# A streaming encoder layer on eight cores: the first norm's factor moved behind the input projection, and GpSimd writing the blocks that feed the MLP

## The chip, the cores and the metric

The kernel runs on the 8 cores of one Trainium2 chip. No core talks to another: each takes half of one of the four prompts and two of the sixteen sample streams. The time is device microseconds (us) of the slowest core, median of several runs.

## The reference, cut to what matters

One layer and a last norm. `x` is 1024 channels wide; `w_in` gives 1536 columns, split into pool channels `a`, `u` and `v` of 512 each.

```python
h = rmsnorm(x, norm1_g)                  # y = x * rsqrt(mean(x*x) + EPS) * g
z = h @ w_in                             # (tokens, 1536) = [a | u | v]
a, u, v = z[..., :512], gelu(z[..., 512:1024]), gelu(z[..., 1024:])
d = trailing_means(a, windows 2, 4, 8, 16) - a
pool_out = einsum('btgc,gce->btge', d, pool_w) * pool_scale
gmlp_out = u * (masked_ws @ v + gmlp_b)  # over 128 tokens, 4 heads
x = x + concat([pool_out, gmlp_out]) @ w_out
f = rmsnorm(x, norm2_g) @ w_up           # 1024 -> 4096
x = x + square(relu(f)) @ w_down         # 4096 -> 1024
y = rmsnorm(x, normf_g)
```

Beside `y` it returns the last 15 rows of `a` of each stream and `v` of the sample streams.

## The kernel before, in words

Each core has 33 blocks of 128 tokens, in 11 tiles of three blocks (`NT = 3`, `NS = 11`, `TOK = 384`). A block `t` of `x` lies in one of nine slots of `X` (tokens on partitions, float32). The order of all work is written out by hand as one list of steps, `TL`. Each engine walks it and issues its share of every step, with semaphore waits, so each engine works in the order of the list.

The steps that matter, for tile `g`, block `t` or pass `j`:

- `sq1`, `ch1`: ScalarE sums the squares of a block, VectorE makes the reciprocal root by Newton steps for three blocks (11 short operations). The same for the last norm is `sqf`, `chf`; `apf` applies it and `ys` stores `y`, `xl` loads the next block into that slot.
- `ap1`: VectorE writes x times factor times gain as bf16 into one of four buffers `HB`. `trp1`: eight 128x128 transposes on TensorE into a PSUM bank, copied by ScalarE to `HT` (channels on partitions).
- `wi` (m = 0 to 7): `a` and `u` transposed, eight matmuls of 384 columns each from `WIN` and `HT`; ScalarE copies `a` to `A` or does gelu into `UT`. `v` (n = 0 to 2): eight matmuls of 512 columns, gelu on ScalarE into `V`.
- `pl`: trailing means of one group on VectorE (one to four additions of shifted rows, then `DT`). `gm`, `mx`: the mixing matmuls, then two VectorE operations (`GT`, `MIXT`). `wo`: `w_out`, added to `x` by VectorE.
- `ap2`, `trp2`: as `ap1` and `trp1` for the second norm, to `H2T`; here the factor is already left out and is applied when the product of `w_down` is added (`down_add`). `sq2`, `va2` make that factor.
- `up` (32 per tile): eight matmuls of 384 columns, relu by ScalarE, square by VectorE into `ST`. `dn`: `w_down`, 24 matmuls of 512 columns a step, eight steps a tile.

Tiles 0 and 1 go through the MLP as a pair (`pup`, `pdn`, in `pair_mid`). From then on `period(j)` interleaves the MLP of tile `j` with the front (`wi` to `wo`) of tile `j + 1`; period 2 does 24 of its `up` steps ahead of that front.

MLP weights pass through `RING`, five slots of 1 MB. The first 16 loads (`rl`) come from the float32 weights in HBM, issued by GpSimd's queue, which converts them; `st` writes each back as bf16 to `scr`, and later passes load from there on SyncE's queue. PSUM banks are taken in turn: the k-th step that takes one waits for the evacuation of the one eight before it (`take`).

Of the kernel before, what the change touches and what calls it, by code (L numbers as in the profile page):

```python
# [131 lines left out]
def period(j):  # L132

    f = j + 1
    front = f < NS
    b = 3 * j
    base = (j - 1) * 16
    s = []
    if j == 2:
        s += [("up", 2, m) for m in range(4)] + [("rl", base + 5), ("sq1", 9), ("sq1", 10), ("sq1", 11), ("up", 2, 4), ("ch1", 3), ("up", 2, 5), ("ap1", 9),  # L140
                                                 ("up", 2, 6), ("ap1", 10), ("up", 2, 7), ("trp1", 9), ("rl", base + 6), ("up", 2, 8),
                                                 ("ap1", 11), ("up", 2, 9), ("trp1", 10), ("up", 2, 10), ("up", 2, 11), ("trp1", 11)]
        s += [("up", 2, m) for m in range(12, 24)]
        s.insert(s.index(("up", 2, 12)), ("rl", base + 7))
        s.insert(s.index(("up", 2, 16)), ("rl", base + 8))
        s.insert(s.index(("up", 2, 20)), ("rl", base + 9))
        s += [("rl", base + 10)]
        u0 = 24
    else:
        u0 = 0  # L150
    if front:
        s += [("sqf", t) for t in range(b - 3, b)] + [("wi", f, 0), ("wi", f, 1), ("pl", f, 0), ("wi", f, 2), ("chf", j - 1), ("pl", f, 1),
                                                      ("wi", f, 3), ("pl", f, 2)]
# [10 lines left out]
        if b + 6 < NB:
            s += [("sq1", b + 6)]
        s += [("up", j, u0 + 6), ("up", j, u0 + 7), ("rl", base + u0 // 4 + 6)]
        if b + 6 < NB:
            s += [("sq1", b + 7), ("sq1", b + 8)]
        for n in range(NT):
            s += [("wo", f, n, 0), ("wo", f, n, 1), ("ap2", 3 * f + n), ("sq2", 3 * f + n)]  # L170
            if n == 1 and b + 6 < NB:
                s += [("ch1", j + 2), ("ap1", b + 6)]
        m0 = u0 + 8
    else:
        s += [("sqf", t) for t in range(b - 3, b)] + [("up", j, 0), ("chf", j - 1), ("up", j, 1)]
        for n in range(NT):
            s += [("up", j, 2 + n), ("apf", b - 3 + n), ("ys", b - 3 + n)]
# [3 lines left out]
    extra, late = {}, {}
    if front:
        if u0 == 0:
            t0 = 3 * f
# [1046 lines left out]
```

## Time and profile before

| | |
|---|---|
| median of 3 runs | 1311.78 us (1310.43 to 1311.84) |
| profiled execution | 1311.11 us |
| its span, first to last instruction | 1309.5 us (slowest core; the eight have 1304.6 to 1309.5) |
| busy, slowest core | TensorE 96%, VectorE 42%, ScalarE 32%, GpSimd 4% |
| mean granted TensorE clock of the cores | 0.985 to 0.989 of full speed |

The profiled execution is 1.6 us longer than its span; sums over the trace are taken against 1311.11. Busy shares are averages over stages of different kinds.

### The profile page before, as it was taken

What the parts mean: (1) busy time and instruction counts of PE and PEld (TensorE: products, weight loads), DVE (VectorE), ACT (ScalarE), POOL (GpSimd) and SP (SyncE); (2) the same over time, 40 slices, a digit from 0 to 9 for tenths busy, and PEclk for the clock granted to TensorE, in tenths of its full rate; (3) what the DMA queues carried; (4) which work ended last, traced back from release to release, by engine and by line L of the source; (5) the groups of instructions that cost most, each with busy time, mean ns of one, the idle gap of its engine ahead of it and who ended that gap; (6) DMA issues with size and microseconds to landing.
All of it is one profiled execution on the core that took longest, in us unless ns stands there. A gap on an engine that the chain in (4) does not pass through costs nothing.

```text
span 1309.5 us, 20587 instructions; the slowest of 8 cores (1304.6 to 1309.5 us)
## 1 busy us (share of the span) xinstructions
PE 1257.5 (96%) x7188; PEld 681.5 (52%) x7248; DVE 551.7 (42%) x1237; ACT 418.4 (32%) x778; POOL 54.8 (4%) x105
## 2 busy tenths in 40 slices
PE   8889999993999999999999999999999999899997
PEld 4545555552544555555456455545645554464554
DVE  4673643342371651372165146217415612730413
ACT  4433322132531451244045024314503521240322
POOL 5000000000000000000000000000000000100000
PEclk9999999996999999999999999999999999999999
DMA  9997559936355445455654545565454555745752
GB/s 191 190 248 160 118 122 176 225 107 183 130 162 193 160 162 193 161 178 183 215 180 142 198 157 167 195 209 174 146 208 151 171 193 193 124 161 193 250 212 85
DMA packets 38567, 228.07 MB, mean 174 GB/s; under 512 B 5089, under 2 KB 5345, under 8 KB 15938
## 3 DMA queue, kind: packets, MB, share of 16 engines
q1 hardware_dynamic: 23762, 169.62, 37.4%
q0 software_dynamic: 14128, 56.27, 20.2%
q8 instruction: 61, 1.00, 0.3%
q10 hardware_dynamic: 576, 0.85, 0.2%
q14 instruction: 40, 0.33, 0.1%
HBM read 214.47 MB, written 34.43 MB: 190 GB/s over the span
## 4 chain that ended last, share of the span: by engine, by line
PE 87%; DVE 5%; DMA 4%; issue 3%; ACT 1%; POOL 0%; DVEq 0%; ACTq 0%; POOLq 0%
PE ps L560 27%; PE ps L573 27%; PE ps L526 8%; PE ps L476 6%; PE ps L537 6%; PE ps L549 5%; PE ps L489 3%; DMA CST<-consts 2%; PE ps L446 2%; PE ps L589 2%; DVE PQ L902 2%; DMA X<-xall 1%; DMA yall<-X 1%; DVE X L993 1%; PE ps L507 0%
## 5 line engine op out<-in xcount | busy, mean ns | idle before, releaser
L560 PE MATMUL ps<-H2T,RING 128*128 128x384 bf16 x2304 | 387.9, 327 | 0.0
L573 PE MATMUL ps<-RING,ST 128*128 128x512 bf16 x1597 | 351.4, 379 | 1.8
L560 PEld LDWEIGHTS ps<-H2T,RING 128*128 128x128 bf16 x2304 | 224.1, 98 | 145.8 <-issue 2.4
L573 PEld LDWEIGHTS ps<-RING,ST 128*128 128x128 bf16 x1632 | 159.4, 98 | 190.3
L609 ACT ACTIVATE JUNK<-X 128x1024 bf16<-128x1024 f32 (+2 forms) x104 | 106.4, 1023 | 441.3 <-DVE X L809 311.3
L809 DVE SCALAR_TENSOR_TENSOR X<-ps,RS,X 128x512 f32<-128x512 f32 (+1 forms) x103 | 76.5, 745 | 353.1 <-PE ps L573 306.1
L732 ACT ACTIVATE ST<-ps 128x384 bf16<-128x384 f32 x288 | 139.2, 493 | 189.1 <-PE ps L560 188.8
L972 DVE TENSOR_TENSOR ST<-ST 128x384 bf16<-128x384 bf16 x288 | 101.8, 357 | 200.7 <-ACT ST L732 199.6
L476 PE MATMUL ps<-HT,WIN 128*128 128x384 bf16 x640 | 106.6, 326 | 0.0
L537 PE MATMUL ps<-H2T,RING 128*128 128x384 bf16 x512 | 84.5, 326 | 0.0
L476 PEld LDWEIGHTS ps<-HT,WIN 128*128 128x128 bf16 x640 | 62.4, 98 | 41.4
L549 PE MATMUL ps<-RING,ST 128*128 128x512 bf16 x374 | 82.5, 379 | 0.5
L537 PEld LDWEIGHTS ps<-H2T,RING 128*128 128x128 bf16 x512 | 50.0, 98 | 33.2
L446 PE MATMUL ps<-IDB,HB 128*128 128x128 bf16 x528 | 41.0, 222 | 25.5 <-DVE HB L860 25.4
L526 PE MATMUL ps<-WOUT,DT 128*128 128x512 bf16 x229 | 59.4, 379 | 3.1 <-DVE GT L942 1.6
L526 PE MATMUL ps<-WOUT,MIXT 128*128 128x512 bf16 x240 | 61.6, 379 | 0.0
L724 ACT ACTIVATE ST<-ps 128x384 bf16<-128x384 f32 x64 | 31.4, 490 | 91.8 <-PE ps L537 91.8
L549 PEld LDWEIGHTS ps<-RING,ST 128*128 128x128 bf16 x384 | 37.5, 98 | 44.0
L962 DVE TENSOR_TENSOR X<-ps,X 128x512 f32<-128x512 f32 x66 | 44.8, 687 | 29.2 <-PE ps L526 29.2
L489 PE MATMUL ps<-WIN,HT 128*128 128x512 bf16 (+1 forms) x264 | 54.3, 360 | 2.2 <-DMA WIN<-w_in 1.5
L446 PEld LDWEIGHTS ps<-IDB,HB 128*128 128x128 bf16 x528 | 35.3, 99 | 37.4 <-issue 29.2
L1089 POOL DMA_DIRECT2D yall<-X x30 | 16.1, 535 | 917.8 <-DVE X L993 917.3
(128 smaller groups left out, 745.9 us busy)
## 6 DMA issues: line engine op xcount, KB each, us to landing
RING<-scr SPq DMA_DIRECT2D x144, 1024.0 KB, 5.0
scr<-RING SPq DMA_DIRECT2D x16, 1024.0 KB, 12.2
X<-xall POOLq DMA_DIRECT2D x31, 512.0 KB, 8.3
yall<-X POOLq DMA_DIRECT2D x30, 512.0 KB, 4.2
RING<-w_up POOLq DMA_DIRECT2D x8, 1024.0 KB, 13.2
RING<-w_down POOLq DMA_DIRECT2D x8, 1024.0 KB, 13.4
WIN<-w_in POOLq DMA_DIRECT2D x6, 512.0 KB, 21.5
X<-xall SPq DMA_DIRECT2D x2, 512.0 KB, 7.1
```

What stands on the lines that cost most here:

```text
L446: ins = x.transpose(out=o[:, c * 128:(c + 1) * 128], in_=hbuf(f"ap{kind}", t)[:, c * 128:(c + 1) * 128], identity=IDB[:])
L476: ins = x.matmul(o[:, 0:TOK], lhsT=WINC[:, m // 4, (m % 4) // 2, c, (m % 2) * 128:(m % 2) * 128 + 128], rhs=ht(g)[:, c, :], start=(c == 0) ...
L489: ins = x.matmul(o[:, h0 * 256:h1 * 256].rearrange("p (h c) -> p h c", c=256), lhsT=ht(g)[:, c, n * 128:(n + 1) * 128], rhs=WINV[:, h0:h1, ...
L526: ins = x.matmul(o, lhsT=part("DT" if c < 4 else "MIXT", g)[:, c % 4, n * 128:(n + 1) * 128], rhs=WOUT[:, hh, c, :], start=(c == 0), stop= ...
L537: ins = x.matmul(o[:, 0:TOK], lhsT=RING[seq % NRING][:, kk, m4 * 128:(m4 + 1) * 128], rhs=H2T[i][:, kk, :], start=(kk == 0), stop=(kk == 7))
L549: ins = x.matmul(o, lhsT=ST[:, b0 + kk, n * 128:(n + 1) * 128], rhs=RING[seq % NRING][:, kk, :], start=(kk == 0), stop=(kk == 7))
L560: ins = x.matmul(o[:, 0:TOK], lhsT=RING[seq % NRING][:, kk, (m % 4) * 128:(m % 4) * 128 + 128], rhs=H2T[j % 2][:, kk, :], start=(kk == 0), ...
L573: ins = x.matmul(o, lhsT=ST[:, kg * 8 + kk, n * 128:(n + 1) * 128], rhs=RING[seq % NRING][:, kk, :], start=(kg == 0 and kk == 0), stop=(kg ...
L609: x.activation(out=JUNK[0:p, 0:width], in_=src, func=AF.Square, accum_out=SS[kind][0:p, t:t + 1]).then_inc(*A_SQ.hit(*key))
L732: x.activation(out=ST[:, m, :], in_=bank(st)[:, 0:TOK], func=AF.Relu).then_inc(*A_RE.hit(j, m))
L809: return x.scalar_tensor_tensor(out=xb(t)[:, c0:c1], in0=ps_, scalar=RS["2"][:, t % 9:t % 9 + 1], in1=xb(t)[:, c0:c1], op0=ALU.mult, op1=A ...
L972: x.tensor_tensor(out=ST[:, m, :], in0=ST[:, m, :], in1=ST[:, m, :], op=ALU.mult).then_inc(*D_ST.hit(j, m))
```

## The change

From tile 3 (`XG = 3`) on, tiles have no `ap1` and `trp1`. The host passes `x` a second time, laid out by channels (`xt`); a step `xt` on GpSimd's queue loads a tile of it, converting to bf16, straight into `HT`. The gain of the norm is multiplied into `WIN` on the chip once: 24 pieces of 256 KB of `w_in` are loaded again as float32 (`wsl`, on ScalarE's queue, into three staging buffers that lie in `HT`), and VectorE writes each piece times the gain (`ws`). These stand between the steps of the pair's MLP: piece i is loaded behind step 2i and multiplied behind step 2i+5 of 68. The factor of each token is applied to the products: for `v`, where tokens are on partitions, as the `scale` of the gelu on ScalarE; for `a` and `u`, where they are on columns, VectorE multiplies the bank by `R1`, a table of the factors on all partitions, which goes through HBM (`r1s` stores 3 per partition, `r1l` loads them broadcast). `a` goes to `A` that way, `u` into two buffers `UF` and then through the gelu on ScalarE. The `ap2` of these tiles moves from VectorE to GpSimd. The order of `period` is also changed: `v` comes ahead of `wi`, `chf`, `apf` and `ys` come behind `wo` (in period 2, among its first 24 `up` steps), ten `up` steps instead of eight stand ahead of `wo`, and `sq1`, `ch1`, `r1s`, `r1l` of the next tile stand in the `dn` steps.

```diff
+    steps = [k for k in range(at, len(s)) if s[k][0] in ("pup", "pdn")]
+    into = {}
+    for i in range(NWS):
+        into.setdefault(steps[2 * i], []).append(("wsl", i))
+        into.setdefault(steps[2 * i + 5], []).append(("ws", i))
+    s = s[:at] + [x for k in range(at, len(s)) for x in [s[k]] + into.get(k, [])] + [("xt", 3)]
     s += [("pdn", 1, 3, 1, n) for n in range(NT)] + [("rl", 20)]
...
+        own = {0: [("sqf", te), ("sqf", te + 1), ("sqf", te + 2)], 1: [("chf", j - 1)], 2: [("apf", te), ("ys", te)], 4: [("apf", te + 1), ("ys", te + 1)],
+               6: [("apf", te + 2), ("ys", te + 2)], 7: [("xl", tn), ("xl", tn + 1), ("xl", tn + 2)],
+               10: [("sq1", 9)], 11: [("sq1", 10)], 12: [("sq1", 11)], 14: [("ch1", 3)], 17: [("r1s", 3)], 20: [("r1l", 3)]}
...
+        s += [("v", f, 0), ("v", f, 1), ("v", f, 2)] + ([("vc",)] if f == LAST else [])
+        if j > 2:
+            s += [("sqf", te), ("sqf", te + 1), ("sqf", te + 2)]
+        s += [("wi", f, 0), ("wi", f, 1), ("pl", f, 0), ("wi", f, 2), ("pl", f, 1), ("wi", f, 3), ("wi", f, 4), ("pl", f, 2), ("wi", f, 5),
+              ("wi", f, 6), ("wi", f, 7), ("pl", f, 3), ("ah", f)]
+        s += [("xt", f + 1)] if more else [("so",)]
...
+        if j > 2:
+            s += [("up", j, 8), ("up", j, 9)]
...
 # TensorE: what the products of a tile wait for
+                if g < XG:
+                    e.wait_ge(A_HT, 1, g * NT + n)
+                else:
+                    e.wait_ge(XT, g)
+                    e.wait_ge(D_WS, NWS - 1)
...
 # ScalarE
+                elif k == "wsl":
+                    p, h, q = ws_piece(st[1])
+                    e.wait_ge(P_WI, 2, 7)
+                    e.wait_ge(P_V, 2, NT - 1)
+                    if st[1] >= NSTG:
+                        e.wait_ge(D_WS, st[1] - NSTG)
+                    x.dma_start(out=STG[:, st[1] % NSTG, :], in_=w_in[p, h][:, q * 512:q * 512 + 512]).then_inc(*WL[st[1] % NSTG].hit(st[1]))
+                elif k == "r1l":
+                    g = st[1]
+                    e.wait_ge(R1S, g)
...
+                    if m >= 4:
+                        e.wait_ge(D_UF, g, m - 4)
+                        e.wait_ge(D_MX, g - 1, m - 4)
+                        x.activation(out=UT[:, m - 4, :], in_=UF[m % 2], func=AF.Gelu_apprx_tanh).then_inc(*A_U.hit(g, m - 4))
...
 # VectorE
+                elif k == "ws":
+                    i = st[1]
+                    p, h, q = ws_piece(i)
+                    e.wait_ge(LD["g1c"], 0)
+                    e.wait_ge(WL[i % NSTG], i)
+                    x.tensor_tensor(out=WIN[:, p, h * 2048 + q * 512:h * 2048 + q * 512 + 512].rearrange("p (k c) -> p k c", k=2),
+                                    in0=STG[:, i % NSTG, :].rearrange("p (k c) -> p k c", k=2),
+                                    in1=G1C[:, 2 * q:2 * q + 2].unsqueeze(2).to_broadcast([128, 2, 256]), op=ALU.mult).then_inc(*D_WS.hit(i))
...
+                        ins = x.tensor_tensor(out=A[:, m, 16:16 + nf * 128].rearrange("p (n t) -> p n t", n=nf),
+                                              in0=bank(st)[:, 0:nf * 128].rearrange("p (n t) -> p n t", n=nf), in1=R1V[:, 0:nf, :], op=ALU.mult)
...
 # GpSimd
+                elif k == "ap2" and st[1] >= 3 * XG:
+                    t = st[1]
+                    e.wait_ge(LD["g2"], 0)
+                    e.wait_ge(D_WO, grp(t), t % NT, 1)
+                    hb_free(e, st)
+                    x.tensor_tensor(out=hbuf(*st)[:], in0=xb(t), in1=G2B[:], op=ALU.mult).then_inc(*G_HB.hit(*st))
+                elif k == "xt":
+                    g = st[1]
+                    e.wait_ge(P_WI, g - 1, 7)
+                    e.wait_ge(P_V, g - 1, NT - 1)
+                    if g == XG:
+                        e.wait_ge(D_WS, NWS - 1)
+                    x.dma_start(out=HT[:], in_=xt[g]).then_inc(*XT.hit(g))
```

TensorE at the start of period 2, before. `ps<-H2T,RING` are its `up` steps (eight matmuls each), `ps<-IDB,HB` the transposes of one block, `ps<-HT,WIN` are `wi`, `ps<-WIN,HT` are `v`:

```order
L560 MATMUL ps<-H2T,RING 128x384 x64
L446 MATMUL ps<-IDB,HB 128x128 x8
L560 MATMUL ps<-H2T,RING 128x384 x16
L446 MATMUL ps<-IDB,HB 128x128 x8
L560 MATMUL ps<-H2T,RING 128x384 x16
L446 MATMUL ps<-IDB,HB 128x128 x8
L560 MATMUL ps<-H2T,RING 128x384 x96
L476 MATMUL ps<-HT,WIN 128x384 x64
L489 MATMUL ps<-WIN,HT 128x512 x24
```

And now, where its 24 `up` steps follow the last steps of the pair's `w_down` in one row:

```order
L584 MATMUL ps<-H2T,RING 128x384 x192
L513 MATMUL ps<-WIN,HT 128x512 x24
L500 MATMUL ps<-HT,WIN 128x384 x64
L584 MATMUL ps<-H2T,RING 128x384 x16
L531 MATMUL ps<-WSMT,V 128x128 x12
L584 MATMUL ps<-H2T,RING 128x384 x48
```

The three groups of transposes ahead of the eighth, tenth and twelfth step are gone, and `v` stands ahead of `wi`.

GpSimd's queue around the same place, now (`yall<-X` is `ys`, `X<-xall` is `xl`, `HT<-xt` is `xt`, `HB<-X,G2B` is `ap2`):

```order
L1186 DMA yall<-X 128x1024 [waits d_y] x3
L1117 DMA X<-xall 128x1024 [waits ys0]
L1117 DMA X<-xall 128x1024 [waits ys1]
L1117 DMA X<-xall 128x1024 [waits ys2]
L1178 DMA HT<-xt 128x3072 [waits p_wi,p_v,d_ws]
L1186 DMA yall<-X 128x1024 [waits d_y] x3
L1117 DMA X<-xall 128x1024 [waits ys3]
L1117 DMA X<-xall 128x1024 [waits ys4]
L1117 DMA X<-xall 128x1024 [waits ys5]
L1178 DMA HT<-xt 128x3072 [waits p_wi,p_v]
L1171 TENSOR_TENSOR HB<-X,G2B 128x1024 [waits ld_g2,d_wo,p_tr]
```

The load of tile 3's `HT` is new and stands behind three loads of `X` that each wait for a store.

VectorE in the pair's MLP, now (`WIN<-HT,G1C` is `ws`, `X<-ps,RS,X` an addition of `pdn`, `ST<-ST` a square of `pup`):

```order
L898 TENSOR_TENSOR WIN<-HT,G1C 128x512
L860 SCALAR_TENSOR_TENSOR X<-ps,RS,X 128x512 x2
L898 TENSOR_TENSOR WIN<-HT,G1C 128x512
L1052 TENSOR_TENSOR ST<-ST 128x384 x2
L898 TENSOR_TENSOR WIN<-HT,G1C 128x512
L1052 TENSOR_TENSOR ST<-ST 128x384 x2
L898 TENSOR_TENSOR WIN<-HT,G1C 128x512
```

One piece now stands behind every two steps, in front of the work of the next step.

## Rows read from the trace of the kernel before

**Rows 1.** The page, busy time of each engine over the span.

```profile
PE 1257.5 (96%) x7188; PEld 681.5 (52%) x7248; DVE 551.7 (42%) x1237; ACT 418.4 (32%) x778; POOL 54.8 (4%) x105
```

**Rows 2.** Stretches: us, PE, PEld, DVE, ACT, POOL busy, PEclk, DMA share, GB/s.

```profile
220.00:349.00 129.00, 107.86 (x612) 59.30 (x615) 44.53 (x99) 35.32 (x65) 4.25 (x8) 0.91 0.62 168
...
655.97:768.30 112.33, 112.07 (x641) 60.47 (x644) 46.58 (x104) 36.36 (x68) 3.20 (x6) 1.00 0.51 178
...
1105.30:1219.82 114.52, 110.88 (x616) 59.07 (x620) 43.13 (x104) 31.54 (x67) 4.33 (x7) 1.00 0.57 164
```

**Rows 3.** Waits of TensorE: engine, line, releaser, us in total, times, longest.

```profile
PE ps L446 <- DVE HB L860: 25.4, 6, 20.9
...
PE ps L507 <- DVE V L932: 3.4, 1, 3.4
```

**Rows 4.** The chain that ended last, inside one period: start, us, what.

```profile
695.58 0.45 PE ps L446 x8
696.03 2.60 PE ps L560 x16
```

**Rows 5.** The same chain at the start of period 2.

```profile
294.24 9.93 DMA yall<-X
304.74 11.33 DMA X<-xall
...
325.01 5.12 PE ps L560 x16
...
349.23 3.91 PE ps L476 x24
```

**Rows 6.** TensorE in order of time, 290 to 350 us.

```profile
292.50 10.56 PE L560 MATMUL ps<-H2T,RING 128*128 128x384 bf16 x64
324.00 1.01 PE L446 MATMUL ps<-IDB,HB 128*128 128x128 bf16 x8 [20.93 <-DVE HB L860]
```

**Rows 7.** Stretches of 1 us, columns as in rows 2.

```profile
306.00:307.00 1.00, 0.00 (x0) 0.00 (x0) 0.00 (x0) 0.00 (x0) 0.00 (x0) 0.56 0.87 221
```

**Rows 8.** ScalarE in order of time, same place.

```profile
316.26 1.06 ACT L609 ACTIVATE JUNK<-X 128x1024 bf16<-128x1024 f32 x1 [2.09 <-DMA X<-xall]
```

**Rows 9.** GpSimd in order of time: two issues of weight loads, the last load of X.

```profile
198.53 0.53 POOL L1036 DMA_DIRECT2D RING<-w_down  x1 [9.49 <-PE ps L549]
208.89 0.53 POOL L1036 DMA_DIRECT2D RING<-w_up  x1 [9.83 <-PE ps L549]
...
308.01 0.53 POOL L1033 DMA_DIRECT2D X<-xall  x1 [2.73 <-DMA yall<-X]
```

**Rows 10.** DMA, 200 to 220 us: queue packets, MB, share; issues, KB, us to landing.

```profile
q0 software_dynamic: 278, 2.03, 73.0%
q1 hardware_dynamic: 209, 1.57, 20.3%
...
scr<-RING SPq DMA_DIRECT2D x2, 1024.0 KB, 13.1
```

**Rows 11.** Stretches of 1 us in that phase, columns as in rows 2.

```profile
204.00:205.00 1.00, 1.00 (x6) 0.49 (x5) 0.03 (x1) 0.00 (x0) 0.00 (x0) 1.00 0.93 123
...
209.00:210.00 1.00, 1.00 (x8) 0.61 (x7) 0.21 (x1) 0.26 (x1) 0.42 (x1) 1.00 0.99 401
```

**Rows 12.** VectorE, one period (655.97 to 768.30 us): groups, busy, mean ns, idle.

```profile
L972 DVE TENSOR_TENSOR ST<-ST 128x384 bf16<-128x384 bf16 x32 | 11.3, 357 | 19.0 <-ACT ST L732 18.9
...
L860 DVE SCALAR_TENSOR_TENSOR HB<-X,RS,G1B 128x1024 bf16<-128x1024 f32 x3 | 3.8, 1281 | 0.2 <-DVE RS L771 0.2
...
L867 DVE TENSOR_TENSOR HB<-X,G2B 128x1024 bf16<-128x1024 f32 x3 | 3.7, 1225 | 0.5 <-DVE X L962 0.3
L902 DVE TENSOR_TENSOR PQ<-A 128x399 f32<-128x399 f32 x4 | 2.3, 573 | 2.0 <-ACT A L692 1.8 <-DVE DT L918 0.2
...
L942 DVE TENSOR_TENSOR GT<-ps,BB 128x384 f32<-128x384 f32 x4 | 2.2, 549 | 0.0
```

**Rows 13.** The page, DMA issues: count, KB each, median us to landing.

```profile
yall<-X ACTq DMA_DIRECT2D x3, 256.0 KB, 2.7
```

**Rows 14.** DMA issues, 160 to 180 us, columns as in rows 13.

```profile
scr<-RING SPq DMA_DIRECT2D x1, 1024.0 KB, 3.8
```

More of the change, by code:

```diff
@@ L134, in period @@
     f = j + 1
-    front = f < NS
+    front, more = f < NS, j + 2 < NS
     b = 3 * j
     base = (j - 1) * 16
-    s = []
+    te, tf, tn = b - 3, b + 3, b + 6
+    s, extra, late = [], {}, {}
+    u0 = 24 if j == 2 else 0
     if j == 2:
[L140 to L148, printed above, removed]
-    else:
-        u0 = 0
@@ L164, in period @@
[L164 to L177, printed above, removed]
+            s += [("up", j, 2 + n), ("apf", te + n), ("ys", te + n)]
@@ L180, in period @@
         m0 = 5
[L181 to L184, printed above, removed]
-            extra = {8: [("va2", t0)], 9: [("trp2", t0), ("va2", t0 + 1)], 11: [("trp2", t0 + 1), ("va2", t0 + 2)], 13: [("trp2", t0 + 2)]}
-            if b + 6 < NB:
-                extra.update({16: [("ap1", b + 7)], 18: [("trp1", b + 6), ("ap1", b + 8)], 20: [("trp1", b + 7)], 22: [("trp1", b + 8)]})
-        else:
-            s += [("va2", 3 * f + n) for n in range(NT)]
-            late = {(0, 1): [("trp2", 3 * f)], (0, 2): [("trp2", 3 * f + 1)], (0, 3): [("trp2", 3 * f + 2), ("ap1", b + 7)],
-                    (1, 0): [("ap1", b + 8), ("trp1", b + 6)], (1, 1): [("trp1", b + 7)], (1, 2): [("trp1", b + 8)]}
     for m in range(m0, 32):
@@ L267, in build_nc @@
         G1B = sb("G1B", [128, D], F32)
+        G1C = sb("G1C", [128, 8], F32)
+        R1 = sb("R1", [128, 128, NT], F32)
+        R1V = R1[:].rearrange("q p n -> q n p")
+        UF = [G1B[:, j * TOK:j * TOK + TOK] for j in range(2)]
         G2B = sb("G2B", [128, D], F32)
@@ L442, in pe_program @@
                     e.wait_ge(D_SET, "id")
-                    e.wait_ge(D_HB, f"ap{kind}", t)
+                    e.wait_ge(G_HB if kind == 2 and t >= 3 * XG else D_HB, f"ap{kind}", t)
                     o = take(st, (A_HT, (kind, t))).bitcast(BF16)
@@ L473, in pe_program @@
                         ht_ready(g, n)
-                    o = take(st, (A_A, (g, m)) if m < 4 else (A_U, (g, m - 4)))
+                    if g < XG:
+                        o = take(st, (A_A, (g, m)) if m < 4 else (A_U, (g, m - 4)))
+                    else:
+                        o = take(st, (D_A, (g, m)) if m < 4 else (D_UF, (g, m - 4)))
                     for c in range(8):
@@ L689, in act_program @@
                             e.wait_ge(D_AH, g - 1)
[L690 to L693 removed]
+                        x.activation(out=A[:, m, 16:16 + TOK], in_=bank(st)[:, 0:TOK], func=AF.Copy).then_inc(*A_A.hit(g, m))
                     else:
@@ L887, in dve_program @@
                         e.wait_ge(D_C, "now")
[L888 removed]
+                    e.wait_ge(A_A if g < XG else D_A, g, q)
                     if g == 0:
@@ L976, in dve_program @@
                     e.wait_ge(P_DN, "p", *st[1:])
-                    e.wait_ge(D_HB, "ap2", t)
+                    e.wait_ge(G_HB if t >= 3 * XG else D_HB, "ap2", t)
                     if c > 0:
```

156 lines of the change are left out of this document (109 added, 47 removed).

## The prediction

> **What bounds the kernel now.** I read the busy shares first: TensorE is busy 1257.5 of 1309.5 us, no other engine over 42% [rows 1]. Then the stretches: in a period of the middle TensorE is busy 112.07 of 112.33 us, at the full clock; VectorE works 46.6 us of it and ScalarE 36.4 [rows 2]. So in the seven even periods only TensorE's own work counts, and work on the others is free as long as it is in time. Two stretches are not full: 220 to 349 us (107.86 of 129) and the last tile's front (110.88 of 114.52). The waits of TensorE name both holes: 20.9 us at once, in front of a transpose, for VectorE's `HB`, and 3.4 us in front of `gm`, for VectorE's copy of `V` [rows 3].
>
> The first hole in the chain: the store of block 1 takes 9.93 us, the load into its slot 11.33 us [rows 5]; then `sq1`, `ch1`, `ap1`. ScalarE starts the square of block 10 at 316.26 after waiting for its load [rows 8], and TensorE, which had begun its `up` steps at 292.50 and run eight of them, stands from 303.07 to 324.00 [rows 6]. From 306 us on the granted clock falls to half [rows 7], and the first 16 matmuls of the `up` steps afterwards take 5.12 us where 16 take 2.60 at full clock [rows 5, 4]. `wi` begins at 349.23 [rows 5].
>
> **The change part by part.**
>
> *Transposes.* Tiles 3 to 10 lose 24 steps `trp1` on TensorE. One costs 0.45 us in the chain [rows 4]. The three of tile 3 lie in the first hole and are counted there. 21 x 0.45 = 9.45 us, all on the path.
>
> *The first hole.* The 24 `up` steps of period 2 now follow one another: 292.50 + 24 x 1.30 (16 matmuls, two steps, take 2.60 [rows 4]) = 323.7 us, where `v` may begin if `HT` is loaded. That is 25.5 us ahead of 349.23. What is late next is the new load of `HT`. It stands on GpSimd's queue behind the last load of `X`, issued at 308.01 [rows 9], so it starts at about 308.6 and its bytes come behind those of the `X` loads, which land at about 316 [rows 8]. It moves 0.79 MB and converts. The nearest rows are the converting weight loads: 2.03 MB took 73.0% of the DMA engines for 20 us, so 7.2 us per MB [rows 10], here 5.7 us. 316 + 5.7 = 321.7 if nothing else moves; now TensorE does not stop, so one ring load of 1 MB more starts every 5.2 us, and two of them may share the time. A ring load takes 20.3% x 20 / 1.57 = 2.6 us of the engines per MB [rows 10]. With none of them in the way the load is in time (323.7), with two and a late end it lands at about 331. I take 326.5, one of the two ahead and about 2 us of latency and shares lost. `v` begins at 326.5 and the part is worth 349.2 - 326.5 = 22.7 us (25.5 to 15.7; at the low end another 2.5 us goes to the half clock, 5.12 against 2.60, since the clock fell about 3 us into the hole of before). ScalarE now waits for blocks 9 to 11 among its relus; TensorE is eight banks ahead of it, and step 20 needs relu 12, done at about 318.0 against a start at 318.5. It just fits, and up to 2 us of lateness lie inside the wait for `HT`.
>
> *The last tile.* The copy of `V` comes ahead of `wi` now, so the 3.4 us go. Instead VectorE must empty eight banks of `wi` and begins 5.2 us later, as `v` goes first. Stepping through its queue with the durations of VectorE's groups [rows 12] (0.55 for a bank, 0.57 for each shifted addition, the last tile's a little longer), `mx` ends about 30.1 us after the start of the front; `wo` could begin at 29.3, and the banks of `gm` hold `up` up by some tenths. That leaves 1.4 us: a gain of 2.0 (0 to 3.4).
>
> *Rescaling the weights.* 24 pieces, 6.3 MB, are loaded between 187 and 265 us, and VectorE does 24 multiplications of 128x512 (about 0.65 us each, by the 0.55 for 384 columns): 16 us on an engine that is busy a third of that time, so free. The loads are not: in this phase the queues already take 73.0 + 20.3% of the DMA engines, and a plain store of 1 MB takes 13.1 us beside the converting loads [rows 10]. A piece is wanted at VectorE five steps after its issue, 6.5 us in `up` steps (5 x 1.3). Alone 256 KB take 2.7 us [rows 13]. The store of 1 MB beside the converting loads takes 13.1 us, one with the engines to itself 3.8 [rows 14]; stretched as much, a piece takes 9.3 us. Three pieces are in flight, so that is 3.1 us per piece, against 2.6 wanted behind two `up` steps and 3.4 behind two `pdn` steps. About 13 pieces lie in `up` steps: 13 x 0.5 = 6.5 us late. Not stretched, it costs nothing; if a piece took as long as the whole store, 4.4 us per piece would make 13 x 1.8 + 11 x 1.0 = 34 us, less the 10 us that TensorE's eight banks can cover: 24. I take a loss of 5.0 us, near the middle row (0 to 24).
>
> *`a` and `u` over VectorE.* 8 multiplications per tile from PSUM with a table from SBUF: nearest row `GT<-ps,BB`, 549 ns [rows 12], 4.4 us; less three `ap1` (1281 ns) and three `ap2` (1225 ns), 7.5 us. VectorE has less work than before, and ScalarE loses seven operations. In the order: `wi` ends 15.6 us after the start of the front, VectorE ends `pl` at about 20.8 and `mx` at 27.1, `wo` begins at 29.3. Covered by 2.2 us. If the table's stride doubled the time of the eight, `mx` would end at 31.6: 2.3 us lost a period.
>
> *`ap2` on GpSimd.* No row shows a computation on GpSimd. On VectorE it takes 1225 ns. The third block is ready 11.2 us after `wo` begins and its transposes stand at about 17.7, with all three in turn from 4.3 us on: up to 4.5 us apiece nothing waits. I take nothing, since the bound is 3.7 times VectorE's duration. The Trainium skill (GPSIMD Engine Reference, Performance versus the Vector engine) has GpSimd at about twice VectorE's time for two inputs; by it one `ap2` would take an estimated 2.4 us and the sum stays as it is. No run shows it yet.
>
> *Sum.* 9.45 + 22.7 + 2.0 - 5.0 = 29.2 us. 1311.1 (the profiled execution, 0.7 under the median) - 29.2 = 1281.9.
>
> **The rivals.**
>
> *`HT` comes late enough for the clock to fall* (wait of 5 us and more). For it: 292 to 331 us would be a stretch with 1 MB of ring loads every 5.2 us beside six blocks of `X` and `y`. Against: the queue of ring loads is at most two deep. Worth 22.7 - 13.2 = 9.5 less: 1291. Chance 0.12.
>
> *VectorE or GpSimd misses `wo` or `trp2` in each period.* 8 x 2.3 = 18 us less: 1300. For it: only 2.2 us of cover; against: no two-input operation of such a shape takes over 0.57 us [rows 12]. Chance 0.10.
>
> *The pieces come one per converting load, and the kernel is slower.* At 204 us, with a store outstanding behind a converting load, the engines are 93% busy and move 123 GB/s, hardly more than the converting load alone (1 MB per 7.2 us is 146); at 209 us they move 401 [rows 11]. So the store may have had next to nothing until the other was through. A piece that is served once per converting load comes every 10.4 us (198.53 to 208.89 [rows 9]). 24 x 10.4 = 250 us instead of 77, VectorE stands in front of each, `ps` banks and squares wait behind it, and the time is 1282 + 5 + 173 - 5 = about 1455. Less is enough: it turns the result at (77 + 34 + 5) / 24 = 4.8 us per piece. Against: once TensorE stops, so do the converting loads, and the pieces get the engines. That puts a loss of 10 to 20 us nearer than 170. The Trainium skill (DMA: Bandwidth & Descriptors, queue arbitration) says that an engine takes whole packets of many descriptors from one ring before it turns to the next; the 123 and 401 GB/s agree with that, though no row isolates it. Chance of ending slower: 0.10. A loss here of 15 to 20 us, still faster, at 1295: 0.05.
>
> *The change moves no time*, since a new wait eats the hole: 0.03.
>
> My forecast, 1272 to 1291: 0.60.
>
> **How the numbers follow.** The best case is 9.45 + 25.5 + 3.4 = 38.4: 1272.7. The range must leave out no more than 2 in 10: forecast 0.60, late `HT` 0.12, the loss at the weights 0.05 and the lighter half of the missed `wo` 0.05 make 0.82, which reaches to 1300. So 1272 to 1300. 0.2%, 2.6 us, is about what a measurement of this kernel can tell. Faster: 0.60 + 0.12 + 0.10 + 0.05 = 0.87. Same 0.03, slower 0.10.
>
> **What would show it.** The page: transposes x336 where there were x528. The middle period 110.98 us (112.33 - 3 x 0.45) with TensorE full; more means a missed `wo` or `trp2`, and the waits would name `HB` or `MIXT`. At the start of period 2 a wait of some 3 us for `HT<-xt`, or none, or over 5 with the clock down behind it. Between 187 and 265 us waits of VectorE for `HT<-w_in`: under 1 us each is harmless, and the wait of TensorE for VectorE there should stay near 5 us in total; over 34 and the kernel is slower. GpSimd's `HB<-X,G2B` below 4.5 us. What would make the forecast wrong first is the rescaling phase, the one place where the change adds traffic to full DMA engines.

## The result: slower by 0.33%, where 2.2% faster was forecast

The changed kernel took 1316.11 us (median of 17 runs, from 1312.63), the kernel before 1311.54 in the same runs; the ratio is 1.0033, with a 95% interval of 1.0026 to 1.0041. Runs in which one die was disturbed are left out of this ratio and of those below, while the times are medians of all runs. The forecast was 1282 us, with 1272 to 1300 as its range. The profiled execution spans 1313.0 us, 3.5 more than the one of before. Its page has fewer matmuls (6996 for 7188 [rows 1]; the 192 missing ones are 24 steps of eight transposes) and fewer operations of ScalarE, more of GpSimd:

```profile
PE 1254.0 (96%) x6996; PEld 671.3 (51%) x7056; DVE 545.2 (42%) x1285; ACT 382.8 (29%) x714; POOL 116.0 (9%) x137
```

A middle period, and the front of the last tile up to where `wo` can begin (columns as in rows 2):

```profile
665.94:776.93 110.99, 110.73 (x616) 59.08 (x620) 44.36 (x106) 32.58 (x60) 10.85 (x10) 1.00 0.63 190
...
1109.90:1138.55 28.65, 27.73 (x167) 15.54 (x166) 19.73 (x55) 10.77 (x21) 2.77 (x4) 1.00 0.38 85
```

112.33 [rows 2] has become 110.99, as forecast (110.98), with TensorE full. So the loss sits ahead of the middle. TensorE in order of time through the phase in which the weights are rescaled (`ps<-H2T,RING` of line 561 are `pup`, `ps<-RING,ST` `pdn`, line 584 `up` of period 2; in brackets the idle time before):

```profile
208.45 14.46 PE L561 MATMUL ps<-H2T,RING 128*128 128x384 bf16 x88
226.12 2.76 PE L561 MATMUL ps<-H2T,RING 128*128 128x384 bf16 x16 [3.21 <-ACT ST L775]
235.29 5.46 PE L561 MATMUL ps<-H2T,RING 128*128 128x384 bf16 x24 [6.41 <-ACT ST L775]
243.58 5.12 PE L573 MATMUL ps<-RING,ST 128*128 128x512 bf16 x23 [2.83 <-DVE ST L1052]
249.35 15.70 PE L573 MATMUL ps<-RING,ST 128*128 128x512 bf16 x71 [0.65 <-DVE ST L1052]
264.88 2.76 PE L561 MATMUL ps<-H2T,RING 128*128 128x384 bf16 x16
270.72 9.26 PE L561 MATMUL ps<-H2T,RING 128*128 128x384 bf16 x56 [3.08 <-DVE X L860]
282.15 10.94 PE L561 MATMUL ps<-H2T,RING 128*128 128x384 bf16 x56 [2.17 <-ACT ST L775]
...
314.99 27.46 PE L584 MATMUL ps<-H2T,RING 128*128 128x384 bf16 x168
```

The six waits add up to 18.35 us; most of the other 4 went to matmuls at a lower clock just after them (the granted clock was 0.83 of full between 220 and 240 us and 0.91 between 280 and 300; in the kernel before it was 1.00 in both). Period 2 begins at 314.99 where it began at 292.50 [rows 6]: 22.5 us late. Who was late is read from ScalarE in the same stretch. The rows of the DMA issue are requests of pieces, `ST<-ps` are relus of `pup`:

```profile
214.81 0.34 ACTq L714 DMA_DIRECT2D HT<-w_in  x1
215.24 0.87 ACT L775 ACTIVATE ST<-ps 128x384 bf16<-128x384 f32 x2 [4.69 <-PE ps L561]
225.06 0.33 ACTq L714 DMA_DIRECT2D HT<-w_in  x1
225.49 0.87 ACT L775 ACTIVATE ST<-ps 128x384 bf16<-128x384 f32 x2 [9.37 <-DVE WIN L898]
234.22 0.33 ACTq L714 DMA_DIRECT2D HT<-w_in  x1
234.66 0.87 ACT L775 ACTIVATE ST<-ps 128x384 bf16<-128x384 f32 x2 [8.29 <-DVE WIN L898]
```

and from VectorE, the multiplications of the pieces:

```profile
214.04 0.69 DVE L898 TENSOR_TENSOR WIN<-HT,G1C 128x512 bf16<-128x512 f32 x1 [4.50 <-DMA HT<-w_in]
224.28 0.69 DVE L898 TENSOR_TENSOR WIN<-HT,G1C 128x512 bf16<-128x512 f32 x1 [8.09 <-DMA HT<-w_in]
233.45 0.69 DVE L898 TENSOR_TENSOR WIN<-HT,G1C 128x512 bf16<-128x512 f32 x1 [7.01 <-DMA HT<-w_in]
```

A piece lands late; VectorE stands; ScalarE's next request waits for the buffer that VectorE has not freed; ScalarE's relus stand behind that request; TensorE has no bank. The totals (waits, whole span) and the landing times (DMA issues 200 to 220 us, then the page):

```profile
DVE WIN L898 <- DMA HT<-w_in: 42.4, 10, 8.1
ACT ST L775 <- DVE WIN L898: 35.3, 10, 9.4
...
PE ps L561 <- ACT ST L775: 11.8, 3, 6.4
```

```profile
HT<-w_in ACTq DMA_DIRECT2D x4, 256.0 KB, 21.3
...
HT<-w_in ACTq DMA_DIRECT2D x24, 256.0 KB, 10.1
```

The second place is the start of period 2, on TensorE:

```profile
346.46 5.74 PE L584 MATMUL ps<-H2T,RING 128*128 128x384 bf16 x24 [4.00 <-ACT ST L783]
353.76 5.34 PE L513 MATMUL ps<-WIN,HT 128*128 128x512 bf16 x24 [1.57 <-DMA HT<-xt]
358.94 2.76 PE L500 MATMUL ps<-HT,WIN 128*128 128x384 bf16 x16
363.04 7.96 PE L500 MATMUL ps<-HT,WIN 128*128 128x384 bf16 x48 [1.33 <-ACT ST L783]
...
375.56 0.33 PE L531 MATMUL ps<-WSMT,V 128*128 128x128 bf16 x3 [1.80 <-DVE A L908]
...
379.47 0.48 PE L531 MATMUL ps<-WSMT,V 128*128 128x128 bf16 x3 [3.00 <-DVE G1B L921]
...
391.04 0.81 PE L550 MATMUL ps<-WOUT,DT 128*128 128x512 bf16 x3 [0.64 <-DVE MIXT L1036]
```

and on ScalarE. `JUNK<-X` are the squares of blocks 9 to 11, `rrow<-RS` stores the factors, `R<-rrow` loads the table:

```profile
344.79 1.06 ACT L633 ACTIVATE JUNK<-X 128x1024 bf16<-128x1024 f32 x1 [5.11 <-DMA X<-xall]
...
350.00 0.33 ACTq L719 DMA_DIRECT2D rrow<-RS  x1
...
361.97 0.33 ACTq L725 DMA_DIRECT2D R<-rrow  x1
362.40 1.25 ACT L783 ACTIVATE ST<-ps 128x384 bf16<-128x384 f32 x3 [10.72 <-DMA rrow<-RS]
```

In the kernel before, that stretch ends with this row:

```profile
376.89 0.81 PE L526 MATMUL ps<-WOUT,DT 128*128 128x512 bf16 x3 [1.01 <-DVE MIXT L954]
```

From the period's start to `wo` of tile 3 it took 84.4 us before (292.50 [rows 6] to 376.89) and takes 76.05 now: a gain of 8.3. The chain of waits shows why it is no more: the store of 1.5 KB took 11.90 us and the load of the table 7.37, one after the other, and `a` waits for both:

```profile
350.00 11.90 DMA rrow<-RS
...
361.97 7.37 DMA R<-rrow
```

The whole account of the slowest core, in us gained, by the stretches of TensorE in order of time:

| stretch | forecast | measured |
|---|---|---|
| rescaling, up to period 2 | -5.0 | -22.5 |
| period 2 to `wo` of tile 3 | 22.7 | 8.3 |
| transposes of tiles 4 to 10 (seven times 1.35 and 1.34) | 9.45 | 9.4 |
| last tile's front (28.65 against 30.41) | 2.0 | 1.8 |
| the rest | 0 | -0.5 |
| sum | 29.2 | -3.5 |

### The profile page after: what moved, and what is told of

Same layout as the page of the kernel before. It is cut to its first block, busy times and chain, and to the rows that moved or that the text cites. A ratio compares the mean times of both kernels' runs of the same rounds, so it can differ in the third digit from the quotient of the medians.

```text
span 1313.0 us, 20248 instructions; the slowest of 8 cores (1303.8 to 1313.0 us)
## 1 busy us (share of the span) xinstructions
PE 1254.0 (96%) x6996; PEld 671.3 (51%) x7056; DVE 545.2 (42%) x1285; ACT 382.8 (29%) x714; POOL 116.0 (9%) x137
## 4 chain that ended last, share of the span: by engine, by line
PE 78%; DMA 11%; DVE 6%; issue 3%; ACT 1%; POOL 0%; DVEq 0%; ACTq 0%; POOLq 0%
PE ps L597 27%; PE ps L584 25%; PE ps L550 8%; PE ps L500 6%; DMA HT<-w_in 6%; PE ps L561 4%; PE ps L513 3%; PE ps L573 3%; DMA CST<-consts 2%; DVE PQ L986 1%; PE ps L467 1%; DMA X<-xall 1%; PE ps L613 1%; DMA rrow<-RS 1%; DMA yall<-X 1%
## 5 line engine op out<-in xcount | busy, mean ns | idle before, releaser
L584 PEld LDWEIGHTS ps<-H2T,RING 128*128 128x128 bf16 x2304 | 225.1, 98 | 155.2 <-issue 11.3
L860 DVE SCALAR_TENSOR_TENSOR X<-ps,RS,X 128x512 f32<-128x512 f32 (+1 forms) x103 | 76.0, 744 | 326.1 <-PE ps L597 292.5
L762 ACT ACTIVATE V<-ps,RS 128x512 bf16<-128x512 f32 x23 | 15.6, 690 | 235.5 <-PE ps L513 235.5
L1171 POOL TENSOR_TENSOR HB<-X,G2B 128x1024 bf16<-128x1024 f32 x24 | 56.5, 2353 | 158.9 <-DVE X L1046 158.9
L775 ACT ACTIVATE ST<-ps 128x384 bf16<-128x384 f32 x64 | 29.7, 490 | 115.7 <-PE ps L561 80.3
L573 PEld LDWEIGHTS ps<-RING,ST 128*128 128x128 bf16 x384 | 37.3, 98 | 47.7 <-issue 4.1
L697 ACT ACTIVATE H2T<-ps 128x1024 bf16<-128x1024 bf16 x36 | 36.7, 1022 | 28.5 <-PE ps L467 28.5
## 6 DMA issues: line engine op xcount, KB each, us to landing
HT<-w_in ACTq DMA_DIRECT2D x24, 256.0 KB, 10.1
```

What stands on the lines that cost most here:

```text
L573: ins = x.matmul(o, lhsT=ST[:, b0 + kk, n * 128:(n + 1) * 128], rhs=RING[seq % NRING][:, kk, :], start=(kk == 0), stop=(kk == 7))
L584: ins = x.matmul(o[:, 0:TOK], lhsT=RING[seq % NRING][:, kk, (m % 4) * 128:(m % 4) * 128 + 128], rhs=H2T[j % 2][:, kk, :], start=(kk == 0), ...
L860: return x.scalar_tensor_tensor(out=xb(t)[:, c0:c1], in0=ps_, scalar=RS["2"][:, t % 9:t % 9 + 1], in1=xb(t)[:, c0:c1], op0=ALU.mult, op1=A ...
L1171: x.tensor_tensor(out=hbuf(*st)[:], in0=xb(t), in1=G2B[:], op=ALU.mult).then_inc(*G_HB.hit(*st))
```

## Experiments

Each is the changed kernel with the edit shown. Ratios are to the kernel before, run on the same chip. "Start" is the start of period 2, "stretch" the time from there to `wo` of tile 3, both read from TensorE in order of time (changed kernel: 314.99 and 76.05). In the text they are those of the slowest core. No core waits for another, so the eight cores of one execution are eight readings; the slowest core is often one of the latest to start. Here are the means of the eight, with the lowest and the highest start ("front" is the time from the first of `v` and `wi` of tile 3 to its `wo`):

| kernel | start | stretch | front |
|---|---|---|---|
| before | 291.2 (289.1 to 293.2) | 82.4 | 27.7 |
| changed | 311.1 (308.0 to 315.0) | 75.7 | 38.7 |
| E1 | 291.2 (288.5 to 293.1) | 76.7 | 40.1 |
| E2 | 305.2 (299.1 to 308.6) | 75.4 | 38.6 |
| E7 | 295.1 (290.7 to 298.4) | 76.2 | 39.4 |
| E8 | 305.3 (303.3 to 307.9) | 74.1 | 38.0 |
| E3 | 309.0 (305.9 to 311.3) | 68.7 | 33.5 |
| E4 | 307.2 (304.9 to 309.9) | 74.8 | 39.2 |
| E5 | 309.0 (305.2 to 311.9) | 66.7 | 29.3 |
| E6 | 308.4 (305.9 to 311.1) | 76.3 | 39.4 |
| C1 | 291.1 (289.5 to 293.3) | 70.6 | 33.9 |
| C3 | 290.6 (288.8 to 293.0) | 67.4 | 32.4 |
| C4 | 292.1 (289.4 to 294.3) | 63.0 | 28.9 |

The changed kernel and E3 to E6 have the same work ahead of the start but for one small load in E5. Their five means lie between 307.2 and 311.1, 308.9 on average: by them the rescaling costs 17.8 us, 4.7 less than the 22.5 of the one core above.

**E1, the gain multiplied in place.** The 24 loads go, the 24 multiplications stay, now from bf16 to bf16, which rounds the weights once more.

```diff
-    into.setdefault(steps[2 * i], []).append(("wsl", i))
...
-    e.wait_ge(WL[i % NSTG], i)
+    e.wait_ge(P_WI, 2, 7)
+    e.wait_ge(P_V, 2, NT - 1)
...
-    in0=STG[:, i % NSTG, :]...
+    in0=WIN[:, p, h * 2048 + q * 512:h * 2048 + q * 512 + 512]...
```

> The changed kernel, but the 24 pieces are not loaded again: VectorE multiplies the gain into WIN where it lies, bf16 to bf16 (one rounding more). The 24 multiplications stay at their places. Theory of the loads (the start of period 2 moved from 292.5 to 315.0 us because VectorE waits for HT<-w_in, 42.4 us in the trace): period 2 starts at 293 to 294, and the time falls by 15 to 22 us from 1316, to 1294 to 1301; not the whole 22 need come through, since the same store of y follows. Rival, the multiplications themselves (24 x 0.69 us on VectorE between the squares) hold the work up: period 2 starts at 305 or later and the time falls by less than 10 us.

Measured: 1294.2 us, ratio 0.9877 (0.9858 to 0.9897). Start 293.13, stretch 77.5. TensorE had no wait in the phase on any of the eight cores:

```profile
293.13 27.46 PE L583 MATMUL ps<-H2T,RING 128*128 128x384 bf16 x168
```

Time and start came as the theory of the loads had them, and the eight starts are back at those of the kernel before: the whole loss of the phase is the loads' and not VectorE's work.

**E2, pieces of half the bytes, E7, the same with six slots.** E2 loads 256 columns of each piece and uses them twice, so that the second half of `w_in` is left out. E7 puts six such pieces into the same space and multiplies each eleven steps behind its request, not five.

```diff
-    x.dma_start(out=STG[:, st[1] % NSTG, :], in_=w_in[p, h][:, q * 512:q * 512 + 512])...
+    x.dma_start(out=STG[:, st[1] % NSTG, 0:256], in_=w_in[p, h][:, q * 512:q * 512 + 256])...
...
-    in0=STG[:, i % NSTG, :]...
+    in0=STG[:, i % NSTG, 0:256].unsqueeze(1).to_broadcast([128, 2, 256]),
```

```diff
-NWS, NSTG = 24, 3
+NWS, NSTG = 24, 6
...
-        into.setdefault(steps[2 * i + 5], []).append(("ws", i))
+        into.setdefault(steps[2 * i + 11], []).append(("ws", i))
...
```

> The changed kernel, with pieces of 128 KB instead of 256 KB: each load brings the first half of its columns, and the multiplication (same size) uses that half twice, so the second half of the w_in weights is replaced by the first. Same number of loads, same packets, half the bytes. If bytes are what the DMA engines lack, the delay of the phase (22 us) falls by half or more, period 2 starts at 304 or earlier, and a piece lands in 5 to 6 us (10.1 before). If a piece waits for its turn behind the converting weight loads, bytes do not matter: the landing stays at 9 to 10 us, period 2 starts at 312 to 315, and the time stays within 3 us of 1316.

> The changed kernel with the 24 pieces of the projection weights at half their size (128 KB, the other half of each block of weights repeats the first) and, in the space so freed, six staging slots in place of three, so that a piece is asked for eleven steps ahead of its multiplication instead of five. The weights that result are wrong in their second halves. Beside the kernel with half pieces and the old lead (1309.1, second period at 308.2 us), only the lead changes. Theory A (what costs in the rescaling phase is that a piece lands some 10 us, at times 20 us, after its request while its multiplication stands in VectorE's order only five steps of about 2.1 us later, so that the half-steps behind it wait): with a lead of some 23 us nearly all pieces are there, the second period starts at about 293 to 296 us, and the time is 1294 to 1298. Theory B (the space that the pieces take on the DMA engines delays the ring's own loads, or VectorE's added work delays the squares): the second period starts near 308 again, and the time stays near 1309.

Measured: E2 1309.1 us, ratio 1.0005 (0.9975 to 1.0035), start 308.17. E7 1303.7, ratio 0.9938 (0.9923 to 0.9954), start 298.10. Half the bytes took the median landing of a piece over the phase from 10.1 only to 8.7 us, but that of the pieces issued between 200 and 220 us from 21.3 to 13.1 (on the eight cores from 14.0 to 25.0 down to 9.1 to 13.1). The start came 6.8 us earlier, by the means 3.8 against the 308.9. Neither side of the expectation held: bytes count, and are the smaller part. Doubling the slots and the lead at equal bytes brought the start another 10.1 us forward (by the means too), though a piece landed no sooner (11.3 us). TensorE in E7 waited twice in the phase:

```profile
256.23 2.76 PE L561 MATMUL ps<-H2T,RING 128*128 128x384 bf16 x16 [1.13 <-DVE X L860]
261.36 14.84 PE L561 MATMUL ps<-H2T,RING 128*128 128x384 bf16 x80 [2.37 <-DVE X L860]
...
298.10 27.46 PE L584 MATMUL ps<-H2T,RING 128*128 128x384 bf16 x168
```

So at half the bytes most of the loss is the landing time against the depth of the staging. Six slots of the full size were not run, so how much depth alone would give back stays open. E7's start misses the 293 to 296 that theory A expected (by the means it is inside), and its time misses the 1294 to 1298; the start is 5.6 us over 292.5, by the means 3.9, about the loss that the forecast gave to this phase.

**E8, the pieces asked for by SyncE.** The whole `wsl` branch moves from `act_program` to `sp_program`; same slots, same places in the order.

> The changed kernel with only this: the 24 pieces of the projection weights are asked for by SyncE, which has no work but transfers, and no longer by ScalarE. In the changed kernel a piece's request waits until its staging slot is free (for VectorE's multiplication three pieces earlier), and on ScalarE the relus of the half-steps stand behind that request (ScalarE waits 35.3 us in all for VectorE's multiplications), so TensorE runs out of squares. Theory A (the stall passes by way of the request in ScalarE's order): without it a late piece only holds VectorE, the second period starts some 5 to 12 us earlier than the 315.0 us of the changed kernel, 303 to 310, and the time is 1300 to 1308. Theory B (it passes by way of VectorE's own order, where the squares and residual additions stand behind the late multiplication, and three slots are the limit however they are asked for): the second period starts at 309 to 315 as before, and the time is 1309 to 1316. Theory C (SyncE's stores and ring loads now stand behind the requests, and TensorE waits for weights): later than 315, over 1316.

Measured: 1306.6 us, ratio 0.9973 (0.9964 to 0.9982), start 307.87. Theory A held in time and start. ScalarE no longer stands for VectorE, but TensorE still waits, now for VectorE's squares behind late multiplications:

```profile
232.66 7.90 PE L573 MATMUL ps<-RING,ST 128*128 128x512 bf16 x24 [4.17 <-DVE ST L1045]
247.50 17.68 PE L573 MATMUL ps<-RING,ST 128*128 128x512 bf16 x72 [6.93 <-DVE ST L1045]
```

On all eight cores the waits of TensorE in the phase are for these squares. The request in ScalarE's order is thus not needed for most of the loss: 7 of the 22.5 us went with it, by the means 3.7 of 17.8, and the 14 to 15 that are left come by VectorE's order. The split is rough, since the edit also changed how long a piece takes from its request: those issued between 200 and 220 us landed after 12.3 us, not 21.3, with no byte less.

**E3, block 1's output and block 2's input later.** `ys` of blocks 3 to 5 and `xl` of 12 to 14 go behind the front's `wi`, out of the first 24 `up` steps.

```diff
+        if j == 2:
+            s += [("ys", te + n) for n in range(NT)] + [("xl", tn + n) for n in range(NT)]
...
```

> The changed kernel, with the three stores of y (blocks 3 to 5) and the three loads of x behind them, in period 2, put behind the wi steps of tile 3 on GpSimd's queue instead of behind the load of HT; the last norm's operations stay where they are. Theory of contention: the store of the factors (11.9 us) and the load of their table (7.4 us) are slow because 1.5 MB of y are stored beside them; without these they take 3 to 5 us each, ScalarE stands 3 us instead of 10.7, and the front of tile 3 gets 6 to 9 us shorter: 1307 to 1310. Rival: the ring loads alone fill the engines, the two transfers stay above 8 us and 6 us, and the time moves by under 3 us; or ap2 of tile 3 gets late behind the loads of x, which would show as a wait for HB.

Measured: 1305.6 us, ratio 0.9963 (0.9946 to 0.998). Stretch 68.4 us, 7.7 less. The table's load took 3.3 us, not 7.4, its store still 11.4; on the eight cores the two together took 14.0 to 16.7 us, where they had 19.3 to 23.8. The wait for `HT<-xt` stayed (3.2 us). The theory of contention, 3 to 5 us for each, held for the load on this core and not for the store. The earlier start (311.31) is part of this run's gain and has nothing to do with the edit, which leaves alone all that comes before it.

**E4, tile 3's way through HBM on SyncE's queue.**

```diff
+                elif k == "r1s" and st[1] == XG:
...
+                    e.wait_ge(D_RS, "1", g * NT + NT - 1)
+                    x.dma_start(out=rrow[g], in_=RS["1"][:, c0:c0 + NT]).then_inc(*R1S3.hit(g))
...
```

> The changed kernel, with the store of the factors and the load of their table for tile 3 issued on SyncE's queue, so that ScalarE does not stand before the relus and gelus behind it. If ScalarE's standing (10.7 us) is what delays the front of tile 3, the gain is 4 to 8 us: 1308 to 1312. If the table itself is late, TensorE still waits for VectorE's evacuation of the banks of wi, and the time moves by under 3 us.

Measured: 1311.2 us, ratio 1.0004 (0.9994 to 1.0014); start 309.90, stretch 75.0, store 12.5 us, load 7.0. With ScalarE free of the wait the stretch gained 1.1 us, 0.9 by the means: it is the way itself that is late, on either of the two queues. The time came where the first expectation had it, but through the earlier start, which the edit does not touch.

**E5, tile 3's table from elsewhere.** The load is made in the pair's phase and reads other data; store of the factors as before.

```diff
+                elif k == "st" and st[1] == 4:
+                    x.dma_start(out=R1[:].rearrange("q p n -> q (p n)"), in_=xt[XG][:, 0, :]).then_inc(*R1L.hit(XG))
...
-                elif k == "r1l":
+                elif k == "r1l" and st[1] > XG:
```

> The changed kernel, but the table R1 of tile 3 alone is loaded long before, from other numbers (a row of x), so nothing waits for the round trip through HBM; the store of its factors is still issued. The a and u of tile 3 get a wrong factor. If the round trip (11.9 us for the store, 7.4 us for the load) is what makes the front of tile 3 take 37.3 us from v to wo where 27.3 would do, the time falls by 8 to 10 us from the changed kernel (1316 in its own runs, sister runs on this chip near 1311) and ScalarE has no wait for rrow. If the banks are held up by something else (the multiplications on VectorE, the late squares), the time moves by under 3 us.

Measured: 1308.4 us, ratio 0.9975 (0.9963 to 0.9987). Stretch 71.3, 4.8 less than in the changed kernel; from `v` to `wo` 30.5 where it had 37.3 (before, from `wi`, 27.8). This core understates it, as its `v` came late, 40.8 us after the start. By the means the stretch is 9.0 us shorter and the front 9.4: 28.8 to 30.5 on the eight cores against 36.8 to 42.1. So the way through HBM is what makes tile 3's front long, as expected, and without it the front is within 2 us of the 27.7 of before. The ratio fell by 0.0058, 7.6 us, a little short of the 8 to 10.

**E6, `ap2` of all tiles on VectorE again.**

```diff
-                elif k == "ap2" and st[1] < 3 * XG:
+                elif k == "ap2":
...
```

> The changed kernel with ap2 of tiles 3 to 10 on VectorE again, all else as changed: GpSimd's part alone is undone. On GpSimd one takes 2.35 us and lies inside a cover of 4.5 us, so I expect the same period (110.98 us) and a time within 3 us of the changed kernel. The rival, that GpSimd and VectorE block each other at SBUF and that this costs the changed kernel something on the path, would show as a shorter period and 5 us or more less.

Measured: ratio 1.002 (1.0007 to 1.0033), that is about 1313 us by the runs that the ratio uses (the median of all ten is 1325.8), and 110.99 us from one `v` to the next (664.16 to 775.15). No cost and no gain from GpSimd can be seen in a period, and the time is within the 3 us that were expected: the moved work was free on either engine.

**C1, C3, C4, the edits together.** C1 is E1 with E3. C3 also asks for tile 3's `xt` ahead of `trp2` of blocks 6 and 7. C4 is C3 with the table of E5.

```diff
-    s += [("trp2", t) for t in (6, 7)]
+    s += [("xt", 3)] + [("trp2", t) for t in (6, 7)]
...
-    s = s[:at] + [x for k in range(at, len(s)) for x in [s[k]] + into.get(k, [])] + [("xt", 3)]
+    s = s[:at] + [x for k in range(at, len(s)) for x in [s[k]] + into.get(k, [])]
```

> Both edits that gained: the gain is multiplied into WIN in place (no second load of the weights), and the stores of y 3 to 5 with the loads of x behind them stand behind the wi steps of tile 3. If the two are separate causes, the gains add: 1294.2 less some 6 us, 1286 to 1290. If the first removed the contention that the second relieved, it stays at 1292 to 1295.

> As the one with both edits, and the load of HT for tile 3 is issued at about 271 us, ahead of the transposes of tile 2, where the DMA engines are idle, instead of behind the loads of x at about 309 us. If the store of 1.5 KB of factors takes 11 to 15 us because it stands behind the converting load of HT, it now takes 5 us or less and the time falls by another 5 to 8 us: 1280 to 1284. If the ring loads hold it up, it stays above 10 us, and the gain is only the wait for HT itself, 1 to 3 us.

> The kernel with the three edits (gain multiplied in place, first block's output and next-but-one block's input moved behind the projection, tile 3's transposed input asked for earlier; 1286.7), and tile 3's factor table read early from other data instead of by the way through HBM, so that tile 3's channel products get wrong factors. Theory A (the way of the factors through HBM is still on the path of tile 3 in that kernel): the stretch from the second period's start to the output projection, 70.3 us there, comes down by 2 to 6 us to nearly the 64.5 us that the products alone take, and the time is 1281 to 1285. Theory B (with the earlier loads gone the way through HBM is hidden): no difference, 1286 to 1287.

Measured: C1 1289.6 us, ratio 0.984 (0.9823 to 0.9856), stretch 71.2: the two gains add, as expected. C3 1286.7, ratio 0.9823 (0.9803 to 0.9843), stretch 70.3; `v` no longer waits for `HT`. C4 1285.2, ratio 0.9795 (0.9781 to 0.981), stretch 65.0. The three starts are 293.34, 289.88 and 294.25. `v` and `wo` of C4:

```profile
324.88 5.74 PE L585 MATMUL ps<-H2T,RING 128*128 128x384 bf16 x24 [3.16 <-ACT ST L786]
330.45 5.34 PE L514 MATMUL ps<-WIN,HT 128*128 128x512 bf16 x24
...
359.29 1.78 PE L551 MATMUL ps<-WOUT,DT 128*128 128x512 bf16 x4 [2.02 <-DVE MIXT L1040]
```

C3 computes the whole of the reference and beats both kernels, the one before by 1.8%. The expectation for C3 held for the store and failed for the time: with the load of `HT` out of its way the store took 2.5 us, 2.5 to 4.7 on the eight cores where C1 has 7.2 to 12.2. But the load of the table behind it took 11.9 us, 6.5 to 11.9 where C1 has 2.9 to 8.3, and the time fell by 2.9 us and not by 5 to 8. The way through HBM still costs C3 5.3 us of the stretch, 4.4 by the means. VectorE stood for the table with the first `a`:

```profile
338.86 1.26 DVE L910 TENSOR_TENSOR A<-ps,R 128x384 f32<-128x384 f32 x2 [9.87 <-DMA R<-rrow]
```

The intervals of C3 and C4 overlap, so that a gain in time is not shown.

## Why the prediction was wrong, by its own steps

**Transposes: right.** 9.45 forecast, 9.4 measured, and a period of 110.99.

**`ap2` on GpSimd: right.** 2.35 us each, inside the bound of 4.5, with nothing waiting (E6). The group on the page:

```profile
L1171 POOL TENSOR_TENSOR HB<-X,G2B 128x1024 bf16<-128x1024 f32 x24 | 56.5, 2353 | 158.9 <-DVE X L1046 158.9
```

The Trainium skill (GPSIMD Engine Reference, Performance versus the Vector engine) has GpSimd at about twice VectorE's time. The estimate of 2.4 us by it agrees with this row.

**`a` and `u` over VectorE, and the last tile: right.** No `MIXT` wait in the middle periods; 1.8 of 2.0 us gained at the end.

**Rescaling: the mechanism was named and its size wrong.** The step "I take a loss of 5.0 us, near the middle row (0 to 24)" measured 22.5 on the slowest core, and about 18 by the means. Two sentences under it failed. "Stretched as much, a piece takes 9.3 us": the median was 10.1, which is near, but the four issued between 200 and 220 us took 21.3 in the median, 1.6 times the 13.1 us [rows 10] that I had taken as the worst case. And the loss was worked out as a mean rate over all pieces (three in flight, 3.1 us each, 13 x 0.5), as if lateness averaged out; it does not. The forecast had the two numbers that show it, 6.5 us from a piece's issue to its use and 9.3 us to land, and compared the rates instead. An early piece gains nothing. A late one stops VectorE with the squares behind it (E8), and ScalarE's request for the piece three later with the relus behind that, and the next pieces leave late too. Nor could "the 10 us that TensorE's eight banks can cover" be spent on that: with relus and squares stopped on their own queues, the banks are not emptied. E7 shows the missing term: depth. With six slots of half the bytes the remaining loss was 5.6 us. The kernel ended slower, but not by the rival of one piece per converting load: the chain shows pieces of 13.7, 21.8, 13.6, 13.1 and 10.2 us, not 24 of 10.4 in a row.

**First hole: a term was left out of the sum.** "`v` may begin" at 34.0 us after the period's start; it began at 38.8. "Up to 2 us of lateness lie inside the wait for `HT`": the squares were later than that, since the third block of `X` landed at 344.65 (issued 330.22, 14.43 us), 29.7 us into the period where I had reckoned 23.5, beside the load of `HT` and the stores of `yall` that the new order asks for right behind it. TensorE then stood 4.0 us for a relu. That is 4.8 of the 14.4 us missing. The other 9.6 come between `v` and `wo`: the way of the factors through HBM stands in the diff, and the prediction gave it no price at all for tile 3, whose norm is worked out immediately ahead of its products, whereas the later tiles have a whole period for it. Store and load took 11.90 + 7.37 us. By the means E5 gives 9.4 us of the front back without them, which is nearly the whole 9.6; E3 gives 5.2 by taking other traffic away. Part of it is the clock behind the waits: it was 0.50 from 380 to 384 us, and 48 matmuls of `up` took 10.35 us here and 7.96 in C4.

**Rivals.** "Late `HT`" (1291) came in a mild form, 1.6 us (up to 3.8 on the other cores), without its fall of the clock. Its price takes the half clock off twice: 349.2 - 331 is 18.2 us, which the 2.5 us make 15.7, and the 13.2 takes 2.5 more. "Pieces" (slower, 0.10) named the right place and the right side with the wrong size; a loss of 15 to 20 us there, which is what came by the means, had a chance of 0.05. What decided was the sum of two misses, on the slowest core each 14 to 18 us; E1 alone undoes the first and would have put the time inside the range.

## What to carry to other kernels

When loads are added to a phase with full DMA engines, compare the longest landing, not the mean, with the lead that the staging slots give, and count what stands behind the wait on each of the engines that request and use them. If a value is already on the chip, work on it there: the second reading of the weights saved one rounding here, and the multiplication in place of E1 was some 20 us cheaper. A value that goes through HBM is a store and a load in turn at the landing times of that moment; where its consumer is the next thing in line it needs a term in the sum.

## What the hardware showed that was not expected

A store of 1.5 KB took 11.9 us (11.4 to 15.5 in E1 to E5) in a phase with 1 MB, 512 KB and 768 KB transfers in flight, and 2.5 us in C3. The Trainium skill (DMA: Bandwidth & Descriptors, Queues, rings and completion order) says that the increment of a semaphore lands only after every earlier write of the same DMA engine, across its queues; the size of the store had indeed next to no part in these times. C3 agrees with it: there the converting load of 768 KB was asked for some 60 us before the store, and the store took 2.5 to 4.7 us on the eight cores, against 7.2 to 12.2 in C1. That names the transfer that held the store up; that it did so by this order of writes is not shown.

Halving a piece changed its median landing from 10.1 to 8.7 us, so over the phase most of the time of a 256 KB load is waiting. Where the phase is fullest, between 200 and 220 us, the bytes counted (21.3 and 13.1 us), and so did who asked for it and when: on SyncE's queue (E8) a piece of full size landed there after 12.3 us. The forecast had cited the rule of the Trainium skill (DMA: Bandwidth & Descriptors, Queues, rings and completion order) that an engine takes whole packets from one queue before it turns to the next; no run isolates it.

The start of period 2 scatters where the phase ahead of it is the same or nearly so: by 7 us between the cores of one execution (307.99 to 314.99 in the changed kernel), and by 3.8 us between the means of five. What sets it stays open. So of the 22.5 us charged to the phase some 5 belong to this core and this execution, and what E3 and E5 give back is read from the stretch behind the start and not from it.
